# Layer 2's mixer with its depthwise convolution on TensorE and attention on four heads at a time, in eight interleaved steps

## The chip, the cores and the metric

One core of one Trainium2 chip. The metric is the device time of one execution in microseconds (us), the median of three runs.

## The reference

A trunk of two layers on 512 rows of 1024 values, all in f32. Layer 1 (`l = 0`) mixes with a gated MLP and forgetting attention; layer 2 (`l = 1`) with sliding-window attention and a convolution module. Each layer goes on with a mixture of 32 experts and a gated embedding. The change acts on the mixer of layer 2:

```python
# layer 2, a = rmsnorm(h, norm_mix[1])                       a: 512 x 1024
q, k, v, z_d = jnp.split(a @ odd_w_in[0], (512, 640, 768), axis=-1)   # 1792 columns
# attention: 8 query heads, 2 key/value heads of 64, window 128, in blocks of 128 rows
q, k = partial_rope(rmsnorm(q, q_g), pos), partial_rope(rmsnorm(k, k_g), pos)
s = q_block . k_band * 64 ** -0.5          # 128 x 256 scores: the block and the one ahead of it
s = where(in_band & not_pad, s, -inf)
prob = softmax(concat([s, sink]))[..., :-1]
y_c = prob . v_band                                          # 512 x 512
# convolution: GLU, causal depthwise conv over 31 rows, LayerNorm, swish
x, gate = z_d[..., :512], z_d[..., 512:]
d = x * sigmoid(gate)
d = depthwise_conv(d, conv_w[0], width=31)   # d[s, c] = sum_k w[k, c] * x[s - 30 + k, c]
y_d = silu(layernorm(d, conv_ln_g[0], conv_ln_b[0]))
h = h + concat([y_c, y_d]) @ odd_w_out[0]                    # 1024 x 1024
```

## The kernel before

The five engines run programs of their own, tied by semaphores. Weights come in blocks of 1 MB through a ring of 12 slots that SyncE fills as slots come free. In layer 2's mixer `odd_pe` computes q and kv with rows on partitions and the two halves of the conv input with channels on partitions. The 31 taps of the conv are multiply-adds of 512 columns on VectorE for channel blocks 0 and 1; for block 2 and half of block 3 ScalarE scales a shifted copy and GpSimd adds it up. Attention goes through 32 units, one for each head and block of 128 rows: scores (f32 product and a bf16 mask), the largest of each row, the exponential, turning, the product with v. Both heads of a pair lie in 128 partitions, of which the query keeps 64 and has zeros in the rest. The taps of block 3 and the LayerNorm of the conv are interleaved with the units, and all stands ahead of the output projection of 128 products.

Of the kernel before, what the change touches and what calls it, by code (L numbers as in the profile page):

```python
# [72 lines left out]
def build(nc, a, out):  # L73
    with ExitStack() as ctx:
# [31 lines left out]
        yT = area(20, 36).rearrange("p (c s) -> p c s", c=KC)  # L106
# [5 lines left out]
        cin = area(36, 45).rearrange("p (j s) -> p j s", j=4)  # L112
        cacc = area(45, 53).rearrange("p (j s) -> p j s", j=4)
        cacc2 = area(53, 55)
        sgc = area(55, 59).rearrange("p (b s) -> p b s", b=2)
        kv = area(8, 12).rearrange("p (t d) -> p t d", t=NT)
        qT1 = [area(k, k + 8).rearrange("p (j s) -> p j s", j=4) for k in (0, 28)]
        sq1 = area(12, 20)
        qp = area(12, 20).rearrange("p (t d) -> p t d", t=NT)
        y1 = qp  # L120
        kT1 = area(20, 22)
        junk_r = area(22, 23)
        sq_k = area(25, 27)
        cd = cin[:, :, 0:SEQ]
# [58 lines left out]
        tapw = sb("tapw", [P, NT, TAPS])  # L183
        tap_rows = work[0:TAPS, int(36 * KB):int(38 * KB)]

        tap_out = (lng, lnb)
# [3 lines left out]
        qk_ss = sb("qk_ss", [P, 2, 32])  # L190
        stat6 = sb("stat6", [P, NT, 6])
# [9 lines left out]
        most = sb("most", [P, 1], I32)  # L201
        x_rows = nc.dram_tensor("x_rows", [SEQ, D], F32).ap()
# [86 lines left out]
        class Attention:  # L289
# [6 lines left out]
            def __init__(self, layer):  # L296
                self.layer, self.base = layer, layer * len(UNITS)

            def blocks(self, i):

                return range(i + 1) if self.layer == 0 else range(max(i - 1, 0), i + 1)

            def scores(self, pe, u):
                hd, i = UNITS[u]
                ks = self.blocks(i)
                n = P * len(ks)
                S = PS[:, u % 3, 0:n]
                if self.layer == 0:
                    j, q, k = hd // 2, qT[hd % 2], kT[:, hd // 2, :]
                else:  # L310
                    j, q, k = hd % 4, qT1[hd // 4], kT1
                if u >= 3:
                    pe.wait_ge(self.exped, self.base + u - 2)
                pe.matmul(S, q[:, j, P * i:P * (i + 1)], k[:, P * ks[0]:P * (i + 1)],  # L314
                          start=True, stop=False)
                if self.layer == 0:


                    pe.matmul(S, pick[:, hd, :], decay[:, 0:n], start=False, stop=False)
                    m = mask[:, P:2 * P]  # L320
                    S = PS[:, u % 3, n - P:n]
                else:
                    m = mask[:, 2 * P - n:2 * P]
                pe.matmul(S, ident_b[:, :], m, start=False, stop=True).then_inc(self.scored, 1)

            def turn(self, pe, u):
                hd, i = UNITS[u]
                pe.wait_ge(self.exped, self.base + u + 1)
                if u >= 2:
                    pe.wait_ge(self.copied, self.base + u - 1)  # L330
                for x in range(len(self.blocks(i))):
                    last = pe.transpose(PS[:, 3 + u % 2, P * x:P * (x + 1)],  # L332
                                        ebuf[:, u % 2, P * x:P * (x + 1)], ident[:, :])
                last.then_inc(self.turned, 1)

            def values(self, pe, u):
                hd, i = UNITS[u]
                ks = self.blocks(i)
                pe.wait_ge(self.copied, self.base + u + 1)
                if u >= 2:  # L340
                    pe.wait_ge(self.written, self.base + u - 1)
                for x, kb in enumerate(ks):
                    v = zv[:, kb, DH * hd:DH * (hd + 1)] if self.layer == 0 else \
                        kv[:, kb, P + DH * (hd // 4):P + DH * (hd // 4 + 1)]
# [4 lines left out]
            def pe(self, pe, between=None):  # L349
# [3 lines left out]
                for u in range(n + 1):  # L353
# [6 lines left out]
                    if between:  # L360
                        between(u)

            def copy_turned(self, eng, u):

                w = P * len(self.blocks(UNITS[u][1]))
                eng.wait_ge(self.turned, self.base + u + 1)
                if u >= 2:
                    eng.wait_ge(self.summed, self.base + u - 1)
                dst, src = ptbuf[:, u % 2, 0:w], PS[:, 3 + u % 2, 0:w]
                if self.layer == 0:  # L370
                    nc.vector.tensor_copy(dst, src).then_inc(self.copied, 1)
                else:
                    nc.scalar.activation(dst, src, ACT.Copy).then_inc(self.copied, 1)

            def act(self, act, between=None):
                for u, (hd, i) in enumerate(UNITS):
                    n = P * len(self.blocks(i))
                    act.wait_ge(self.maxed, self.base + u + 1)
                    if u >= 2:
                        act.wait_ge(self.turned, self.base + u - 1)  # L380
                    if self.layer == 1:
                        nc.scalar.activation(esink[:, u:u + 1], sinks[:, hd:hd + 1], ACT.Exp,
                                             bias=nmax[:, u:u + 1])
# [3 lines left out]
                    if self.layer == 1 and u >= 1:  # L387
                        self.copy_turned(act, u - 1)
                    if between:
                        between(u)  # L390
                if self.layer == 1:
                    self.copy_turned(act, len(UNITS) - 1)

            def dve(self, dve, chain, y, between=None):
                n = len(UNITS)

                def maxima(u):
                    hd, i = UNITS[u]
                    S = PS[:, u % 3, 0:P * len(self.blocks(i))]
                    dve.wait_ge(self.scored, self.base + u + 1)  # L400
                    if self.layer == 0:
                        nc.vector.tensor_reduce(nmax[:, u:u + 1], S, AX.X, ALU.max,
                                                negate=True).then_inc(self.maxed, 1)
                    else:
                        chain.link(nc.vector.tensor_reduce(rinv[:, u:u + 1], S, AX.X, ALU.max))
                        nc.vector.tensor_scalar(nmax[:, u:u + 1], rinv[:, u:u + 1],
                                                sinks[:, hd:hd + 1], -1.0, ALU.max,
                                                ALU.mult).then_inc(self.maxed, 1)

                maxima(0)  # L410
                for u in range(n + 1):
                    if u + 1 < n:
                        maxima(u + 1)
                    if u < n and self.layer == 0:
                        self.copy_turned(dve, u)
                    if u >= 1:
                        v = u - 1
                        hd, i = UNITS[v]
                        if self.layer == 1:
                            dve.wait_ge(self.exped, self.base + v + 1)  # L420
                            chain.link(nc.vector.tensor_tensor(rsum[:, v:v + 1], rsum[:, v:v + 1],
                                                               esink[:, v:v + 1], ALU.add))
                        chain.link(nc.vector.reciprocal(rinv[:, v:v + 1], rsum[:, v:v + 1]))
                        dve.wait_ge(self.summed, self.base + v + 1)
# [3 lines left out]
                    if between:  # L428
                        between(u)

        att = [Attention(0), Attention(1)]
# [125 lines left out]
        def out_pe(pe, l):  # L557
            n0 = first[f"out{l}"]
            pe.wait_ge(yT_act, Y_ACT[l])
            pe.wait_ge(yT_dve, Y_DVE[l])  # L560
            for x in range(4):
                landed(pe, n0 + x)
            for t in range(NT):
                if t >= 2:
                    pe.wait_ge(h_ready, 3 * NT * l + t - 1)
                for n in range(2):
                    for c in range(KC):
                        last = pe.matmul(PS[:, (2 * t + n) % 4, :], yT[:, c, P * t:P * (t + 1)],  # L568
                                         slot(n0 + 2 * n + c // 4, 4)[:, c % 4, :],
                                         start=(c == 0), stop=(c == KC - 1))  # L570
                    last.then_inc(proj_done, 1)

        def out_dve(dve, l, t):
            for n in range(2):
                dve.wait_ge(proj_done, 8 * l + 2 * t + n + 1)
                part = h[:, t, HALF * n:HALF * (n + 1)]
                nc.vector.tensor_tensor(part, part, PS[:, (2 * t + n) % 4, :],  # L577
                                        ALU.add).then_inc(h_ready if n else out_half, 1)


        Y_ACT, Y_DVE = (4, 4 + 6), (4, 4 + 2)
# [18 lines left out]
        def forget_pe(pe):  # L600
# [3 lines left out]
            for j in range(NT):  # L604
                last = pe.transpose(PS[:, 5, 32 * j:32 * j + TAPS], tap_rows[:, P * j:P * (j + 1)],
                                    ident[0:TAPS, 0:TAPS])
            last.then_inc(taps_done, 1)
# [6 lines left out]
        def even_pe(pe):  # L614
# [52 lines left out]
            att[0].pe(pe)  # L667
# [17 lines left out]
            out_pe(pe, 0)  # L685

        def even_act(act, chain):
# [9 lines left out]
            nc.scalar.activation(tapw[:, :, :], PS[:, 5, 0:NT * 32].rearrange("p (j k) -> p j k", j=NT)[:, :, 0:TAPS],  # L697
# [19 lines left out]
            att[0].act(act)  # L717
            y_act(act, 0, (5, 7, 1, 3))

        Y_ORDER = ((4, 5, 6, 7, 0, 1, 2, 3), (0, 1, 2, 3))  # L720

        def y_act(act, l, cs):
            for c in cs:
                act.wait_ge(y_turned, 8 * l + Y_ORDER[l].index(c) + 1)
                nc.scalar.activation(yT[:, c, :], PS[:, c, :], ACT.Copy).then_inc(yT_act, 1)  # L725

        def y_dve(dve, l, cs):
            for c in cs:
                dve.wait_ge(y_turned, 8 * l + Y_ORDER[l].index(c) + 1)
                nc.vector.tensor_copy(yT[:, c, :], PS[:, c, :]).then_inc(yT_dve, 1)  # L730
# [4 lines left out]
        def even_dve(dve, chain):  # L735
# [57 lines left out]
            att[0].dve(dve, chain, yb)  # L793
# [7 lines left out]
            y_dve(dve, 0, (4, 6, 0, 2))  # L801
# [29 lines left out]
        c_done = sem("c_done")  # L831
        c_sig = sem("c_sig")
        c_glu = sem("c_glu")
        c_conv = sem("c_conv")
# [1206 lines left out]
```

## Time and profile before

| what | value |
|---|---|
| device time, median of 3 runs | 1298.15 us (1295.62 to 1300.28) |
| the profiled execution: its time / its span | 1293.89 us / 1292.1 us |
| busy, share of the span: PE / DVE / ACT / POOL | 84% / 35% / 21% / 15% |
| mean granted clock of TensorE | 0.946 of full speed |
| HBM read / written | 267.95 MB / 23.07 MB |
| chain that ended last: PE / DVE / DMA / the queue of SP | 49% / 15% / 15% / 14% |

PE is TensorE's products, PEld its weight loads (they overlap PE), DVE VectorE, ACT ScalarE, POOL GpSimd, SP SyncE. The chain is followed back from the last instruction to what released each one; busy time off that chain costs nothing by itself. The trace shows one f32 product of the source as two instructions.

### The profile page before, as it was taken

Reading aid. Unit: us, or ns where it says so; the run is one execution under the profiler, and the core shown is the slowest. Engines: PE = TensorE matmul, PEld = TensorE weight load, DVE = VectorE, ACT = ScalarE, POOL = GpSimd, SP = SyncE. Lnnn points to the kernel's source line nnn. Section 1 sums busy time; section 2 is a strip of 40 time slices with the busy share of each in tenths; the row PEclk is TensorE's granted clock in tenths of the full one; section 3 lists DMA queues with packets and bytes.
Section 4 is the critical chain, followed back from the end, with each engine's and each line's share of the span. In section 5 each row is a group of like instructions: output and inputs, shape, how many; then the busy total and the mean of one; then the engine's idle time right before and its main releaser. Section 6 shows DMA issues by size and latency. Waiting matters only on the chain.

```text
span 1292.1 us, 14041 instructions
## 1 busy us (share of the span) xinstructions
PE 1082.9 (84%) x5237; PEld 597.4 (46%) x5237; DVE 457.4 (35%) x990; ACT 268.2 (21%) x611; POOL 195.0 (15%) x185
## 2 busy tenths in 40 slices
PE   6999989993997877888989956879849877787798
PEld 3434457542554444543444524554435544454343
DVE  1031357216321111113425996851363111111242
ACT  3121033102000000004431346651200000000230
POOL 8110030001111111000000474510021111110000
PEclk9999999997999999899999986789969999989999
DMA  9721110005799999986430140000339999999711
GB/s 277 277 82 65 66 65 1 17 1 207 297 417 418 417 417 416 417 338 221 174 130 1 66 162 1 1 1 16 124 145 414 417 418 417 417 416 411 267 42 56
DMA packets 70105, 274.93 MB, mean 213 GB/s; under 512 B 9688, under 2 KB 12888, under 8 KB 52648
## 3 DMA queue, kind: packets, MB, share of 16 engines
q1 hardware_dynamic: 55576, 242.26, 47.4%
q0 software_dynamic: 10080, 17.86, 3.9%
q10 hardware_dynamic: 4400, 14.16, 2.9%
q8 instruction: 30, 0.49, 0.2%
q14 instruction: 19, 0.16, 0.0%
HBM read 267.95 MB, written 23.07 MB: 225 GB/s over the span
## 4 chain that ended last, share of the span: by engine, by line
PE 49%; DVE 15%; DMA 15%; SPq 14%; ACT 3%; issue 3%; ACTq 0%; POOLq 0%; DVEq 0%
SPq L1852 14%; PE psum_banks L635 11%; DMA ring<-in_moe_w_up_dram 10%; PE psum_banks L1724 9%; PE psum_banks L568 9%; PE psum_banks L1429 7%; DVE work L1039 4%; PE psum_banks L1455 4%; DMA ring<-in_moe_w_down_dram 2%; PE psum_banks L314 2%; PE psum_banks L885 1%; PE psum_banks L345 1%; PE psum_banks L859 1%; DMA y_rows<-work,y_row 1%; DMA aT<-x_rows,x_row 1%
## 5 line engine op out<-in xcount | busy, mean ns | idle before, releaser
L1429 PE MATMUL psum_banks<-ring,work 128*64 128x256 f32 x2048 | 248.8, 400 | 63.6 <-DMA ring<-in_moe_w_up_dram 45.1
L1429 PEld LDWEIGHTS psum_banks<-ring,work 128*64 128x64 f32 x2048 | 171.2, 144 | 151.7 <-issue 96.8
L635 PE MATMUL psum_banks<-ring,aT 128*128 128x512 f32 x320 | 140.3, 599 | 1.2 <-DMA ring<-in_even_w_in_dram 1.2
L1455 PE MATMUL psum_banks<-ring,work 128*64 128x512 f32 x512 | 116.9, 598 | 8.5 <-DMA ring<-in_moe_w_down_dram 5.1
L1724 PE MATMUL psum_banks<-ring,aT 128*128 128x512 f32 x256 | 112.9, 599 | 2.9 <-ACT aT L464 2.9
L1391 POOL DMA_INDIRECT aT<-x_rows,x_row x32 | 40.9, 1278 | 481.6 <-PE psum_banks L1380 248.3
L568 PE MATMUL psum_banks<-ring,work 128*128 128x512 f32 x256 | 110.4, 593 | 1.4 <-ACT work L725 1.4
L1472 DVE TENSOR_TENSOR work<-work,psum_banks 128x256 f32<-128x256 f32 x32 | 13.5, 421 | 274.9 <-ACT work L1491 274.8
L635 PEld LDWEIGHTS psum_banks<-ring,aT 128*128 128x128 f32 x320 | 61.2, 193 | 77.8 <-issue 77.8
L1491 ACT ACTIVATE work<-psum_banks 128x256 f32<-128x256 f32 x32 | 12.3, 383 | 365.8 <-PE psum_banks L1429 365.8
L568 PEld LDWEIGHTS psum_banks<-ring,work 128*128 128x128 f32 x256 | 48.5, 190 | 62.3 <-issue 60.3
L1724 PEld LDWEIGHTS psum_banks<-ring,aT 128*128 128x128 f32 x256 | 48.6, 193 | 61.6 <-issue 61.6
L1455 PEld LDWEIGHTS psum_banks<-ring,work 128*64 128x64 f32 x512 | 37.2, 136 | 67.7 <-issue 56.4
L1401 POOL DMA_INDIRECT y_rows<-work,y_row x32 | 32.1, 1004 | 181.2 <-DVE work L1484 181.2
L1484 DVE COPY work<-psum_banks 128x512 f32<-128x512 f32 x32 | 22.1, 691 | 105.2 <-PE psum_banks L1455 105.2
L859 PE MATMUL psum_banks<-aT,ring 128*128 128x512 f32 x128 | 55.3, 592 | 0.0
L314 PE MATMUL psum_banks<-work 128*128 128x256 f32 (+3 forms) x128 | 48.9, 468 | 3.2 <-ACT aT L716 2.5
L445 ACT ACTIVATE work<-h_res 128x1024 f32<-128x1024 f32 x24 | 25.4, 1057 | 122.4 <-DVE h_res L577 100.6
L1039 DVE SCALAR_TENSOR_TENSOR work<-work,tapw 128x512 f32<-128x512 f32 x58 | 48.1, 907 | 0.0
L332 PE MATMUL psum_banks<-ident,aT 128*128 128x128 f32 x136 | 29.7, 308 | 21.2 <-ACT aT L384 21.1
L885 PE MATMUL psum_banks<-ring,aT 128*128 128x512 f32 (+1 forms) x128 | 43.6, 502 | 4.2 <-ACT aT L464 4.2
L1464 DVE TENSOR_TENSOR work<-psum_banks,gffn 128x512 f32<-128x512 f32 x64 | 44.0, 687 | 6.9 <-PE psum_banks L1380 6.5
(266 smaller groups left out, 1207.1 us busy)
## 6 DMA issues: line engine op xcount, KB each, us to landing
ring<-in_moe_w_gate_dram SPq DMA_DIRECT2D x64, 1024.0 KB, 23.5
ring<-in_moe_w_up_dram SPq DMA_DIRECT2D x64, 1024.0 KB, 24.2
ring<-in_moe_w_down_dram SPq DMA_DIRECT2D x64, 1024.0 KB, 24.4
ring<-in_even_w_in_dram SPq DMA_DIRECT2D x10, 1024.0 KB, 17.2
ring<-in_ple_w_gate_dram SPq DMA_DIRECT2D x8, 1024.0 KB, 18.5
work<-y_rows ACTq DMA_DIRECT2D x8, 1024.0 KB, 4.9
ring<-in_odd_w_in_dram SPq DMA_DIRECT2D x7, 1024.0 KB, 11.8
ring<-in_even_w_out_dram SPq DMA_DIRECT2D x4, 1024.0 KB, 13.1
```

The source lines that it names most:

```text
L314: pe.matmul(S, q[:, j, P * i:P * (i + 1)], k[:, P * ks[0]:P * (i + 1)], start=True, stop=False)
L568: last = pe.matmul(PS[:, (2 * t + n) % 4, :], yT[:, c, P * t:P * (t + 1)], slot(n0 + 2 * n + c // 4, 4)[:, c % 4, :], start=(c == 0), stop ...
L635: last = pe.matmul(PS[:, m % 4, :], aT[:, c, P * t:P * (t + 1)], slot(n0 + 2 * b + c // 4, 4)[:, c % 4, :], start=(c == 0), stop=(c == KC ...
L859: last = pe.matmul(PS[:, conv_bank(j, g), :], slot(n0 + 2 * g + c // 4, 4)[:, c % 4, P * j:P * (j + 1)], aT[:, c, :], start=(c == 0), stop ...
L885: last = pe.matmul(PS[:, z1_bank(b, t), 0:w], aT[:, c, P * t:P * (t + 1)], rhs, start=(c == 0), stop=(c == KC - 1))
L1039: chain.step(nc.vector.scalar_tensor_tensor(out=acc, in0=src, scalar=w, in1=acc, op0=ALU.mult, op1=ALU.add))
L1391: nc.gpsimd.indirect_dma_start(out=xg[:, q, :], out_offset=None, in_=x_rows, in_offset=bass.IndirectOffsetOnAxis(ap=x_row[:, g:g + 1], axi ...
L1429: last = pe.matmul(PS[CAP * e:CAP * (e + 1), 4, FE * part:FE * (part + 1)], xT[:, q, c, CAP * e:CAP * (e + 1)], slot(ns[2 * part + e], KC) ...
L1455: last = pe.matmul(PS[CAP * e:CAP * (e + 1), 6 + n, :], hidT[:, q, f, CAP * e:CAP * (e + 1)], slot(ns[4 + e], 2)[:, f, HALF * n:HALF * (n ...
L1464: nc.vector.tensor_tensor(xT[:, q, 4 * b:4 * (b + 1), :], PS[:, 2 + b, :].rearrange("p (c s) -> p c s", c=4), gffn[:, l, 4 * b:4 * (b + 1) ...
L1724: last = pe.matmul(PS[:, m % 4, :], aT[:, c, P * t:P * (t + 1)], slot(ng + 2 * n + c // 4, 4)[:, c % 4, :], start=(c == 0), stop=(c == KC ...
L1852: sp.dma_start(slot(m0 + k, c), a[w][l, e].rearrange(rows_of, p=P)).then_inc(slot_loaded[(m0 + k) % SLOTS], 16)
```

## The change

Layer 2's mixer is written anew. The conv input of each block of 128 channels is stored to DRAM with 30 zeros ahead of each row and read back as four copies, each shifted by one more column and 32 partitions further, for each of four groups of 32 channels. A product of 128 contracted rows (4 shifts x 32 channels) then covers four taps, and eight such products into 32 output partitions cover all 31; the stationary operand is 32 columns of diagonal tap weights that GpSimd builds (`eye4` is four unit matrices of 32 above each other). Attention goes through eight steps of four heads: the keys are held twice, on the upper and lower 64 partitions, so that two heads use a half of the rows each; probabilities are scaled ahead of the turning, and the values' product writes the turned output `yT` itself. Every step also holds the input product of a conv block, its taps, or the mean. The order of the input columns becomes q, kv, gate, a. The output projection starts with the attention half while the LayerNorm of the conv is still under way. At the start of the kernel the taps come by eight small loads in place of one, and zero borders are stored to DRAM. The sums of squares, norm and rotation of q and k cover all rows at once in `odd_dve`.

```diff
         add("odd_q", dense_blocks(odd_w, (ODD_Q,)))
-        add("odd_conv", dense_blocks(odd_w, (ODD_A, ODD_GATE)))
         add("odd_kv", [(kblocks(odd_w, 0, KC, ODD_KV, ODD_KV + 256), KC)])
+        add("odd_gate", dense_blocks(odd_w, (ODD_GATE,)))
+        add("odd_a", dense_blocks(odd_w, (ODD_A,)))
...
+        def taps_pe(pe, j):
+            pe.wait_ge(conv_copied if j else c_glu, j if j else 4)
+            pe.wait_ge(shift_loaded[j % 2], 64 * (j // 2 + 1))
+            pe.wait_ge(taps_ready, 2 * (j + 1))
+            for k in range(8):
+                for g in range(4):
+                    last = pe.matmul(PS[32 * g:32 * (g + 1), 7, :],
+                                     (taps_lo, taps_hi)[k // 4][j % 2][:, k % 4, g, :],
+                                     shifted[j % 2][:, g, 4 * k:4 * k + SEQ], start=(k == 0), stop=(k == 7))
+            last.then_inc(conv_done, 1)
...
+        def band_scores_pe(pe, s):
+            i, f, n, k0 = s // 2, s % 2, band_len(s), k_first(s)
+            if s >= 2:
+                pe.wait_ge(att.exped, FIRST + s - 1)
+            m = mask[:, 2 * P - n:2 * P].unsqueeze(1).to_broadcast([P, 2, n])
+            for e in range(2):
+                pe.matmul(PS[:, 2 * (s % 2) + e, 0:2 * n].rearrange("p (c n) -> p c n", c=2), ident_b[:, :], m,
+                          start=True, stop=False)
+            for c in range(2):
+                for e in range(2):
+                    half = slice(DH * e, DH * (e + 1))
+                    last = pe.matmul(PS[:, 2 * (s % 2) + e, n * c:n * (c + 1)],
+                                     qc[half, 2 * f + c, P * i:P * (i + 1)], kc[half, f, k0:k0 + n],
+                                     start=False, stop=(c == 1))
+            last.then_inc(att.scored, 1)
+        def band_turn_pe(pe, s):
+            n = band_len(s)
+            pe.wait_ge(b_scaled, s + 1)
+            if s >= 1:
+                pe.wait_ge(att.copied, FIRST + s)
+                pe.wait_ge(pt_dve, s)
+            for e in range(2):
+                for k in range(n // P):
+                    for c in range(2):
+                        x = 2 * k + c
+                        last = pe.transpose(PS[:, 4 + e, P * x:P * (x + 1)], eb[s % 2][:, e, c, P * k:P * (k + 1)],
+                                            ident[:, :])
+            last.then_inc(att.turned, 1)
+        def band_values_pe(pe, s):
+            i, f, n, k0 = s // 2, s % 2, band_len(s), k_first(s)
+            pe.wait_ge(att.copied, FIRST + s + 1)
+            pe.wait_ge(pt_dve, s + 1)
+            if f == 0 and i >= 1:
+                pe.wait_ge(att.written, FIRST + i)
+            for k in range(n // P):
+                for e in range(2):
+                    last = pe.matmul(PS[DH * e:DH * (e + 1), 6, 256 * f:256 * (f + 1)],
+                                     kv[:, k0 // P + k, P + DH * f:P + DH * (f + 1)],
+                                     pt[:, s % 2, e, 256 * k:256 * (k + 1)],
+                                     start=(k == 0), stop=(k == n // P - 1))
+            last.then_inc(att.summed, 1)
...
+                pe.wait_ge(*added(0, 4 + t))
                 z1_pe(pe, 0, t)
+                if t < 2:
+                    turn_pe(pe, 3, t + 2)
             landed(pe, first["odd_kv"])
             for t in range(NT):
...
                 z1_pe(pe, 1, t)
...
+            for x in range(2):
+                landed(pe, first["odd_gate"] + x)
+            for j in range(4):
+                pe.wait_ge(z1_copied, j + 1)
+                conv_in_pe(pe, j, "odd_gate", j)
+            pe.wait_ge(k_ready, 1)
+            pe.wait_ge(z1_copied, 2 * NT)
+            for f in range(2):
+                for t in range(NT):
+                    last = pe.transpose(PS[:, 4 + f, P * t:P * (t + 1)],
+                                        kd[:, t, f, :, :].rearrange("p b d -> p (b d)"), ident[:, :])
+                last.then_inc(t1_turned, 1)
+            pe.wait_ge(q_ready, 1)
             for c in range(4):
+                if c:
+                    pe.wait_ge(c_sig, c)
                 for t in range(NT):
...
+                    last = pe.transpose(PS[:, q_bank(c), P * t:P * (t + 1)], zq[:, t, P * c:P * (c + 1)], ident[:, :])
+                last.then_inc(t1_turned, 1)
+            for x in range(2):
+                landed(pe, first["odd_a"] + x)
+            conv_in_pe(pe, 7, "odd_a", 0)
+            pe.wait_ge(c_sig, 4)
+            pe.wait_ge(t1_copied, 6)
+            band_scores_pe(pe, 0)
+            for s in range(BAND):
+                if s + 1 < BAND:
+                    band_scores_pe(pe, s + 1)
+                band_turn_pe(pe, s)
+                if s < 3:
+                    pe.wait_ge(c_glu, s + 1)
+                    conv_in_pe(pe, 7, "odd_a", s + 1)
+                elif s < 7:
+                    taps_pe(pe, s - 3)
+                else:
+                    pe.wait_ge(conv_copied, 4)
+                    mean_pe(pe, yT[1][:, 4:8, :], m_done)
+                band_values_pe(pe, s)
+            n0 = first["out1"]
+            for x in range(4):
+                landed(pe, n0 + x)
+            def part(t, c0, c1):
+                for n in range(2):
+                    for c in range(c0, c1):
+                        last = pe.matmul(PS[:, OUT_BANK[1][t] + n, :], yT[1][:, c, P * t:P * (t + 1)],
+                                         slot(n0 + 2 * n + c // 4, 4)[:, c % 4, :],
+                                         start=(c == 0), stop=(c == KC - 1))
+                    if c1 == KC:
+                        last.then_inc(proj_done, 1)
+            pe.wait_ge(att.exped, FIRST + BAND)
+            pe.wait_ge(att.written, FIRST + NT)
+            part(0, 0, 4)
+            pe.wait_ge(m_sub, 4)
+            pe.wait_ge(m_sq, 4)
+            mean_pe(pe, sq_ln, v_done)
+            part(1, 0, 4)
+            part(2, 0, 4)
+            pe.wait_ge(c_silu, 4)
+            for t in range(3):
+                part(t, 4, KC)
+            pe.wait_ge(h_ready, 3 * NT + 1)
...
+            def exps(s):
+                n = band_len(s)
+                act.wait_ge(att.maxed, FIRST + s + 1)
+                if s >= 2:
+                    act.wait_ge(att.turned, FIRST + s - 1)
+                for e in range(2):
+                    for c in range(2):
+                        x = 4 * s + 2 * e + c
+                        nc.scalar.activation(eb[s % 2][:, e, c, 0:n], PS[:, 2 * (s % 2) + e, n * c:n * (c + 1)], ACT.Exp,
+                                             bias=nmax[:, x:x + 1], accum_out=rsum[:, x:x + 1])
+                nc.scalar.activation(esink[:, 4 * s:4 * s + 4], rinv[:, 4 * s:4 * s + 4], ACT.Exp).then_inc(att.exped, 1)
+            exps(0)
+            for s in range(BAND):
+                act.wait_ge(att.turned, FIRST + s + 1)
+                if s >= 2:
+                    act.wait_ge(att.summed, FIRST + s - 1)
+                n = 2 * band_len(s)
+                nc.scalar.activation(pt[:, s % 2, 0, 0:n], PS[:, 4, 0:n], ACT.Copy).then_inc(att.copied, 1)
+                if s + 1 < BAND:
+                    exps(s + 1)
+                if 3 <= s < 7:
+                    j = s - 3
+                    act.wait_ge(conv_done, j + 1)
+                    nc.scalar.activation(yT[1][:, 4 + j, :], PS[:, 7, :], ACT.Copy).then_inc(conv_copied, 1)
+                if s % 2:
+                    i = s // 2
+                    act.wait_ge(att.summed, FIRST + s + 1)
+                    nc.scalar.activation(yT[1][:, 0:4, P * i:P * (i + 1)], PS[:, 6, :].rearrange("p (c s) -> p c s", c=4),
+                                         ACT.Copy).then_inc(att.written, 1)
...
+                dve.wait_ge(c_done, 4 + j + 1)
+                nc.vector.tensor_tensor(yT[1][:, 4 + j, :], yT[1][:, 4 + j, :], PS[:, 7, :], ALU.mult).then_inc(c_glu, 1)
+            def maxima(s):
+                n, f = band_len(s), s % 2
+                dve.wait_ge(att.scored, FIRST + s + 1)
+                cs = slice(4 * s, 4 * s + 4)
+                chain.link(nc.vector.tensor_reduce(
+                    rinv[:, cs].rearrange("p (e c) -> p e c", e=2),
+                    PS[:, 2 * (s % 2):2 * (s % 2) + 2, 0:2 * n].rearrange("p e (c n) -> p e c n", c=2), AX.X, ALU.max))
+                chain.link(nc.vector.scalar_tensor_tensor(out=nmax[:, cs], in0=rinv[:, cs], scalar=-1.0,
+                                                          in1=nsink[:, 4 * f:4 * f + 4], op0=ALU.mult, op1=ALU.min))
+                nc.vector.tensor_tensor(rinv[:, cs], nmax[:, cs], nsink[:, 4 * f:4 * f + 4],
+                                        ALU.subtract).then_inc(att.maxed, 1)
+            def scale(s):
+                n = band_len(s)
+                cs = slice(4 * s, 4 * s + 4)
+                dve.wait_ge(att.exped, FIRST + s + 1)
+                chain.link(nc.vector.tensor_tensor(rsum[:, cs], rsum[:, cs], esink[:, cs], ALU.add))
+                chain.link(nc.vector.reciprocal(rinv[:, cs], rsum[:, cs]))
+                e = eb[s % 2][:, :, :, 0:n]
+                nc.vector.tensor_tensor(e, e, rinv[:, cs].rearrange("p (e c) -> p e c", e=2).unsqueeze(3)
+                                        .to_broadcast([P, 2, 2, n]), ALU.mult).then_inc(b_scaled, 1)
             glu(0)
...
+            maxima(0)
+            scale(0)
+            for s in range(BAND):
+                if s + 1 < BAND:
+                    maxima(s + 1)
+                dve.wait_ge(att.turned, FIRST + s + 1)
+                if s >= 2:
+                    dve.wait_ge(att.summed, FIRST + s - 1)
+                n = 2 * band_len(s)
+                nc.vector.tensor_copy(pt[:, s % 2, 1, 0:n], PS[:, 5, 0:n]).then_inc(pt_dve, 1)
+                if s + 1 < BAND:
+                    scale(s + 1)
+                if s < 3:
+                    glu(s + 1)
...
+                for x, dst in enumerate((taps_lo, taps_hi)):
+                    nc.gpsimd.tensor_tensor(
+                        dst[j % 2], eye4[:, :].unsqueeze(1).unsqueeze(1).to_broadcast([P, 4, 4, 32]),
+                        tapw[:, 4 * x:4 * (x + 1), j, :].unsqueeze(3).to_broadcast([P, 4, 4, 32]),
+                        ALU.mult).then_inc(taps_ready, 1)
...
+        def shift_sp(sp, j):
+            if j == 1:
+                sp.wait_ge(c_done, 8)
+            if j >= 2:
+                sp.wait_ge(conv_done, j - 1)
+            sp.wait_ge(c_glu, j + 1)
+            sp.dma_start(conv_rows[P * j:P * (j + 1), TAPS - 1:TAPS - 1 + SEQ], yT[1][:, 4 + j, :]).then_inc(conv_stored, 16)
+            sp.wait_ge(conv_stored, 32 + 16 * (j + 1))
+            for r in range(4):
+                sp.dma_start(shifted[j % 2][32 * r:32 * (r + 1), :, :],
+                             conv_rows[P * j:P * (j + 1), r:r + REP].rearrange("(g c) s -> c g s", g=4)
+                             ).then_inc(shift_loaded[j % 2], 16)
...
+                    if l == 1 and n == first["odd_a"] + SLOTS:
+                        shift_sp(sp, 0)
+                        shift_sp(sp, 1)
+                    if l == 1 and n == first["out1"] + SLOTS:
+                        shift_sp(sp, 2)
+                        shift_sp(sp, 3)
```

## Rows read from the trace of the kernel before

**Rows 1.** The chain that ended last, in order of time: start us, us, what.

```profile
342.19 6.93 PE psum_banks L1429 x64
...
612.59 6.87 PE psum_banks L1724 x16
...
659.18 8.80 PE psum_banks L885 x16
...
869.40 55.22 PE psum_banks L568 x128
```

**Rows 2.** Groups by shape, 620 to 860 us: busy us, mean ns, idle before.

```profile
L859 PE MATMUL psum_banks<-aT,ring 128*128 128x512 f32 x128 | 55.3, 592 | 0.0
L1039 DVE SCALAR_TENSOR_TENSOR work<-work,tapw 128x512 f32<-128x512 f32 x58 | 48.1, 907 | 0.0
...
L885 PE MATMUL psum_banks<-ring,aT 128*128 128x512 f32 x64 | 29.8, 624 | 4.2 <-ACT aT L464 4.2
...
L885 PE MATMUL psum_banks<-ring,aT 128*128 128x256 f32 x64 | 14.0, 379 | 0.0
```

**Rows 3.** TensorE's waits, 655 to 925 us: total us, times, longest.

```profile
PE psum_banks L874 <- DVE work L1086: 21.6, 1, 21.6
PE psum_banks L332 <- ACT aT L384: 17.4, 18, 3.9
```

More of the change, by code:

```diff
@@ L386, in act, with dve @@
                                          accum_out=rsum[:, u:u + 1]).then_inc(self.exped, 1)
[L387 to L394, printed above, removed]
+            def dve(self, dve, chain, y):
                 n = len(UNITS)
@@ L413, in dve @@
                         maxima(u + 1)
-                    if u < n and self.layer == 0:
+                    if u < n:
                         self.copy_turned(dve, u)
@@ L602, in forget_pe @@
             pe.wait_ge(const_ready, 2)
[L604 to L607, printed above, removed]
+            pe.transpose(PS[:, 5, 0:P], tap_in, ident[:, :]).then_inc(taps_done, 1)
             for c in range(KC):
@@ L792, in even_dve @@
                 ins.then_inc(g_scaled, 1)
-            att[0].dve(dve, chain, yb)
+            att.dve(dve, chain, yb)
             for g in range(GMLP):
@@ new lines, in odd_act, with rope_dve @@
+                nc.scalar.activation(yT[1][:, 4 + j, :], yT[1][:, 4 + j, :], ACT.Silu, bias=cols[:, CLB + j:CLB + j + 1],
+                                     scale=cols[:, CLG + j:CLG + j + 1]).then_inc(c_silu, 1)
+        def rope_dve(chain, x_, v, heads, done):
+            w = heads * NT
+            x1, x2 = v[:, :, :, 0:8], v[:, :, :, 8:16]
+            cos, sin = (rope[:, k, :, :].unsqueeze(2).to_broadcast([P, NT, heads, 8]) for k in range(2))
+            tm = [rope_tmp[:, k, 0:w, :].rearrange("p (t g) d -> p t g d", t=NT) for k in range(4)]
+            chain.step(nc.vector.tensor_tensor(tm[0], x1, cos, ALU.mult))
+            chain.step(nc.vector.tensor_tensor(tm[1], x2, sin, ALU.mult))
+            chain.step(nc.vector.tensor_tensor(tm[2], x2, cos, ALU.mult))
+            chain.link(nc.vector.tensor_tensor(tm[3], x1, sin, ALU.mult))
+            chain.step(nc.vector.tensor_tensor(x1, tm[0], tm[1], ALU.subtract))
+            ins = nc.vector.tensor_tensor(x2, tm[2], tm[3], ALU.add)
+            if done:
+                ins.then_inc(done, 1)
+            else:
+                chain.link(ins)
@@ new lines, in odd_dve @@
+            dve.wait_ge(m_done, 1)
+            for j in range(4):
+                nc.vector.tensor_tensor(yT[1][:, 4 + j, :], yT[1][:, 4 + j, :], PS[:, 7, :],
+                                        ALU.subtract).then_inc(m_sub, 1)
+            dve.wait_ge(v_root, 1)
+            chain.link(nc.vector.reciprocal(ln_inv, ln_root))
+            dve.wait_ge(m_sq, 4)
+            for j in range(4):
+                nc.vector.tensor_tensor(yT[1][:, 4 + j, :], yT[1][:, 4 + j, :], ln_inv, ALU.mult).then_inc(c_scaled, 1)
@@ L1968, in _ @@
             chain.step(g.memset(eps[:, :], EPS))
+            chain.step(g.memset(zeros[:, :], 0.0))
+            chain.step(g.memset(tap_in, 0.0))
             chain.link(g.memset(ident[:, :], 0.0))
```

533 lines of the change are left out of this document (178 added, 355 removed).

## The prediction

> The profile runs from the first input product of layer 2 at 659.18 us to the end of its output projection at 869.40 + 55.22 = 924.6 us: 265 us [rows 1]. Before the softmax loop VectorE binds this stretch (the 31 taps of two blocks, then the norm and rotation of q and k: TensorE stands idle 21.6 us for it), and inside the loop the round trip from head to head binds [rows 2, 3]. Behind it the experts wait for their weights, so what the mixer saves should reach the end.
>
> After the change TensorE itself should bind. Its work: input projections 55.3 + 29.8 + 14.0 = 99 us, unchanged [rows 2]; output projection 55 us, unchanged, and most of the LayerNorm under it [rows 1]; two sets of means, 16 instructions of 512 columns, 7 us. The taps are 128 products of 512 columns on 32 output partitions. Two halves of the array do run side by side before: 64 instructions of 256 columns took 6.93 us, as long as 16 whole-width ones of 512 took (6.87) [rows 1]. If four quarters do likewise, the 256 instructions cost about 28 us. Turning some 80 blocks for attention, 9 to 18 us, and 32 for the norm, 4 us; scores, masks and values, 15 to 27 us. That makes 217 to 238 us. Waits left: about 5 us for the first blocks of aT, 6 us for the first softmax, 3 us at the loop's end, 8 us inside it, since a step's chain over VectorE and ScalarE (about 8 us) lies under its 7 us of projection or taps and the turning beside it. The detour of the conv input over DRAM has a whole step to land. Sum: 239 to 260 us, likeliest 245, against 265: 20 us less, 1278 us.
>
> The strongest way to the other side: only two column groups overlap, as the trace shows for halves, so the taps take 55 us rather than 28 and the time is about 1306 us.
>
> I predict 1278 us, range 1264 to 1300; faster 0.87, same 0.04, slower 0.09.

## The result, and the profile after

| | kernel before | new kernel |
|---|---|---|
| device time, median of 4 runs | 1299.22 us (1295.62 to 1301.11) | 1253.16 us (1252.23 to 1260.77) |
| span of the profiled execution | 1292.1 us | 1251.6 us |
| first input product of layer 2 to the end of its output projection | 659.18 to 924.62: 265.4 us | 660.41 to 884.37: 224.0 us |
| from there to the end | 367.5 us | 367.2 us |

The ratio is 0.9664, with a 95% interval of 0.9627 to 0.9702. The two spans differ by 40.5 us and the mixer's stretch by 41.4; what lies ahead of it is 1.2 us longer (660.41 against 659.18) and what lies behind it 0.3 shorter. The medians differ by 46 us, and the interval (39 to 48 us) holds both.

The page of the new kernel, span and busy time of the engines:

```profile
span 1251.6 us, 13878 instructions
...
PE 1078.3 (86%) x5406; PEld 577.0 (46%) x5406; DVE 360.2 (29%) x758; ACT 224.4 (18%) x516; POOL 135.0 (11%) x152
```

The chain of the new kernel in the stretch, in order of time (start us, us, what), which answers to [rows 1]. L825 is the q and kv product, L833 the conv input, L844 the taps, L851 a mean, L860 the masks, L865 the scores, L880 the turning of the probabilities, L892 the product with the values, L967 the output projection:

```profile
660.41 8.80 PE psum_banks L825 x16
...
679.06 27.81 PE psum_banks L825 x96
706.87 27.47 PE psum_banks L833 x64
...
779.53 7.00 PE psum_banks L844 x64
786.53 1.01 PE psum_banks L892 x8
787.55 0.54 PE psum_banks L860 x2
788.09 1.06 PE psum_banks L865 x8
789.15 1.03 PE psum_banks L880 x8
790.18 7.00 PE psum_banks L844 x64
...
825.75 7.11 PE psum_banks L967 x16
832.85 3.43 PE psum_banks L851 x8
836.29 48.08 PE psum_banks L967 x112
```

Where VectorE, ScalarE and TensorE took turns in the attention part before, the chain in the steps is now TensorE alone, piece against piece. Only the first softmax and the copy ahead of the output projection still break it. A full step is values 1.01, masks 0.54, scores 1.06, turning 1.03, taps 7.00, 10.65 us in all, and the next begins where it ends. One set of taps, 64 instructions of 512 columns, takes 7.00 us.

Groups by shape, 620 to 900 us (busy us, mean ns, idle before), which answer to [rows 2]:

```profile
L833 PE MATMUL psum_banks<-aT,ring 128*128 128x512 f32 x128 | 55.8, 592 | 0.0
...
L844 PE MATMUL psum_banks<-aT 128*32 128x512 f32 x128 | 14.1, 594 | 0.0
```

TensorE's waits of the new kernel, 640 to 900 us (total us, times, longest), which answer to [rows 3]; the first begins ahead of the stretch:

```profile
PE psum_banks L825 <- ACT aT L434: 4.0, 2, 2.8
PE psum_banks L880 <- DVE work L1124: 3.0, 1, 3.0
...
PE psum_banks L967 <- ACT work L1042: 0.8, 1, 0.8
```

The waits of 21.6 us on the rotation and of 17.4 us on the exponentials are gone. What is left stands elsewhere: 3.0 us for VectorE's scaling in the first softmax, and 0.8 for ScalarE's copy of the last attention output, just ahead of the output projection. Of the 4.0 us on the blocks of aT, 2.8 lie ahead of the stretch and 1.2 in it. The granted clock rose as well. Windows over the attention part, of the kernel before and then of the new one (busy us and instructions of each engine, granted clock, DMA share, GB/s):

```profile
785.00:866.00 81.00, 61.66 (x297) 44.73 (x297) 60.00 (x181) 56.63 (x167) 32.83 (x26) 0.79 0.00 1
```

```profile
743.80:825.70 81.90, 78.18 (x505) 33.37 (x502) 31.55 (x63) 24.49 (x89) 6.16 (x6) 1.00 0.36 93
```

The two are nearly equally long, but the second one also holds the input products of three conv blocks and all the taps. It leaves the second mean and most of the LayerNorm of the conv to the output projection, which the first one does not.

### The profile page after: what moved, and what is told of

Read it like the earlier page. It is cut to its first block, busy times and chain, and to the rows that moved or that the text cites. A ratio compares the mean times of both kernels' runs of the same rounds, so it can differ in the third digit from the quotient of the medians.

```text
span 1251.6 us, 13878 instructions
## 1 busy us (share of the span) xinstructions
PE 1078.3 (86%) x5406; PEld 577.0 (46%) x5406; DVE 360.2 (29%) x758; ACT 224.4 (18%) x516; POOL 135.0 (11%) x152
## 4 chain that ended last, share of the span: by engine, by line
PE 59%; DMA 15%; SPq 15%; DVE 5%; ACT 3%; issue 2%; ACTq 0%; POOLq 0%; DVEq 0%
SPq L1881 14%; PE psum_banks L601 11%; DMA ring<-in_moe_w_up_dram 10%; PE psum_banks L1743 9%; PE psum_banks L1448 7%; PE psum_banks L538 4%; PE psum_banks L967 4%; PE psum_banks L833 4%; PE psum_banks L1474 4%; PE psum_banks L825 3%; PE psum_banks L844 2%; DMA ring<-in_moe_w_down_dram 2%; PE psum_banks L513 1%; PE psum_banks L317 1%; DMA y_rows<-work,y_row 1%
## 5 line engine op out<-in xcount | busy, mean ns | idle before, releaser
L1448 PE MATMUL psum_banks<-ring,work 128*64 128x256 f32 x2048 | 245.4, 396 | 66.4 <-DMA ring<-in_moe_w_up_dram 45.7
L967 PE MATMUL psum_banks<-ring,work 128*128 128x512 f32 x128 | 55.3, 593 | 0.8 <-ACT work L1042 0.8
L538 PE MATMUL psum_banks<-ring,work 128*128 128x512 f32 x128 | 55.2, 593 | 0.7 <-ACT work L691 0.7
L833 PE MATMUL psum_banks<-aT,ring 128*128 128x512 f32 x128 | 55.8, 592 | 0.0
L825 PE MATMUL psum_banks<-ring,aT 128*128 128x512 f32 (+1 forms) x128 | 43.6, 502 | 4.0 <-ACT aT L434 4.0
L1399 PE MATMUL psum_banks<-ident,aT 128*128 128x128 f32 x256 | 41.6, 289 | 5.6 <-DMA aT<-x_rows,x_row 5.6
L513 PE MATMUL psum_banks<-ident,work 128*128 128x128 f32 x192 | 26.9, 290 | 16.6 <-DVE work L472 13.0
L1514 ACT ACTIVATE work<-psum_banks 128x512 f32<-128x512 f32 x32 | 19.1, 597 | 120.6 <-PE psum_banks L1474 120.6
```

The source lines that it names most:

```text
L538: last = pe.matmul(PS[:, OUT_BANK[0][t] + n, :], yT[0][:, c, P * t:P * (t + 1)], slot(n0 + 2 * n + c // 4, 4)[:, c % 4, :], start=(c == 0) ...
L825: last = pe.matmul(PS[:, 4 * b + t, 0:w], aT[:, c, P * t:P * (t + 1)], rhs, start=(c == 0), stop=(c == KC - 1))
L833: last = pe.matmul(PS[:, bank, :], slot(n0 + c // 4, 4)[:, c % 4, P * j:P * (j + 1)], aT[:, c, :], start=(c == 0), stop=(c == KC - 1))
L967: last = pe.matmul(PS[:, OUT_BANK[1][t] + n, :], yT[1][:, c, P * t:P * (t + 1)], slot(n0 + 2 * n + c // 4, 4)[:, c % 4, :], start=(c == 0) ...
L1399: last = pe.transpose(PS[:, 2 + b, P * c:P * (c + 1)], xg[:, q, P * (4 * b + c):P * (4 * b + c + 1)], ident[:, :])
L1448: last = pe.matmul(PS[CAP * e:CAP * (e + 1), 4, FE * part:FE * (part + 1)], xT[:, q, c, CAP * e:CAP * (e + 1)], slot(ns[2 * part + e], KC) ...
```

## What held VectorE up in the kernel before

The timeline of the kernel before, inside the rotation of q (start us, us, what). L1142 is GpSimd's add of one tap, L1072 the product with the gain, L1081 to L1084 belong to the rotation:

```profile
762.09 1.79 POOL L1142 TENSOR_TENSOR work<-work,lng 128x512 f32<-128x512 f32 x1
762.79 1.63 DVE L1072 TENSOR_TENSOR work<-work,gq 128x512 f32<-128x512 f32 x1
...
764.02 1.53 POOL L1142 TENSOR_TENSOR work<-work,lnb 128x512 f32<-128x512 f32 x1
764.46 1.17 DVE L1081 TENSOR_TENSOR work<-work,rope_sb 128x64 f32<-128x64 f32 x1
765.55 0.21 DVE L1082 TENSOR_TENSOR work<-work,rope_sb 128x64 f32<-128x64 f32 x1
...
765.69 1.34 POOL L1142 TENSOR_TENSOR work<-work,lng 128x512 f32<-128x512 f32 x1
765.83 1.28 DVE L1084 TENSOR_TENSOR work<-work,rope_sb 128x64 f32<-128x64 f32 x1
```

L1081 and L1082 are the same operation of 64 elements. The one that starts while a GpSimd add is running takes 1.17 us and ends (765.63) just behind the add's end (765.55); the one that starts as the add ends takes 0.21. L1084 waits for the next add in the same way (767.11 behind 767.03). The new kernel, whose GpSimd is idle there, needs 0.22 us for each:

```profile
710.33 0.22 DVE L1061 TENSOR_TENSOR work<-work,rope_sb 128x64 f32<-128x64 f32 x1
```

An operation that takes its tensor from PSUM is not held. Here is one add in the attention part, with the largest score of each row (L405, from PSUM) and a sum of one element (L421, both inputs from SBUF):

```profile
795.00 1.45 POOL L1142 TENSOR_TENSOR work<-work,lng 128x512 f32<-128x512 f32 x1 [0.22 <-ACT lng L962]
795.25 0.41 DVE L405 TENSOR_REDUCE rinv<-psum_banks 128x1 f32<-128x256 f32 x1
...
795.83 0.64 DVE L421 TENSOR_TENSOR rsum<-rsum,esink 128x1 f32<-128x1 f32 x1
```

L405 takes its usual 0.41 us inside the add. The sum of one element takes 0.64 and ends at 796.47, behind the add's end at 796.45.

By the Trainium skill (SBUF — State Buffer, Who interferes with whom) "A DVE instruction with two SBUF inputs contends with a GpSimd instruction that reads SBUF", and by the same section the ports that both share are an exclusive lock, where the order of issue decides who is blocked. The ends in this timeline agree, and both kinds read two operands from SBUF.

## The experiments

Stretch means, as above, the time from the first input product of layer 2 to the end of its output projection. In three runs the first 16 instructions of the stretch took 7.1 us in place of 8.8, with no edit near them, so stretches are good to about 2 us. These three are the runs that leave taps out. The values that reach the router change in them, experts get more than their 64 rows, and the program's rounds for late rows run for most of the time, so that the kernel takes 8946 to 8971 us; there only the stretch can be compared.

### GpSimd's taps cut in the kernel before

```diff
+                w = SEQ if n in (0, TAPS) else 8
-                nc.scalar.activation(tap_out[n % 2][:, :], cin[:, j, k:k + SEQ], ACT.Copy,
+                nc.scalar.activation(tap_out[n % 2][:, 0:w], cin[:, j, k:k + w], ACT.Copy,
...
-                        ins = nc.gpsimd.tensor_tensor(acc, acc, tap_out[n % 2][:, :], ALU.add)
+                        ins = nc.gpsimd.tensor_tensor(acc[:, 0:8], acc[:, 0:8], tap_out[n % 2][:, 0:8], ALU.add)
```

> The kernel before, with the taps that ScalarE scales and GpSimd adds (block 2 and half of block 3) cut to 8 of their 512 columns; all instructions and waits stay, most of these taps' sums are left out. VectorE's own taps are whole. Theory: in the kernel before, VectorE was held up by GpSimd: while GpSimd adds run, a VectorE tap takes 1.11 us of its stretch in place of 0.66, three rotation operations of 64 elements take 1.2 us in place of 0.2, and a sum of one element 0.44 in place of 0.15. Without that, block 1 gives back about 9 us, the rotation 12, so TensorE's wait of 21.6 us goes, and the loop gives back 8: about 28 us less, 1271 us, with the stretch from the first input product of layer 2 to the end of its output projection at about 237 us in place of 265. Rival: what binds VectorE is the number of its own taps and operations, GpSimd only fills its own time: 0 to 5 us less, 1295 us or more. Since the routing to the experts may shift, the stretch of the mixer decides.

The edit shortens two things at once: ScalarE's scaled copies and GpSimd's adds of them. Chain and groups of this run, in which lines behind the edit have a number one higher (L1040 is L1039 of the kernel before, L1073 is L1072, L1082 is L1081):

```profile
665.60 7.11 PE psum_banks L885 x16
...
843.45 57.63 PE psum_banks L568 x128
```

```profile
L1040 DVE SCALAR_TENSOR_TENSOR work<-work,tapw 128x512 f32<-128x512 f32 x58 | 39.0, 749 | 0.0
...
L421 DVE TENSOR_TENSOR rsum<-rsum,esink 128x1 f32<-128x1 f32 x32 | 7.4, 231 | 0.0
...
L1073 DVE TENSOR_TENSOR work<-work,gq 128x512 f32<-128x512 f32 x4 | 2.8, 692 | 0.1
...
L1082 DVE TENSOR_TENSOR work<-work,rope_sb 128x64 f32<-128x64 f32 x4 | 0.9, 225 | 0.1
```

The stretch is 901.1 - 665.6 = 235.5 us, 30 less. VectorE's 58 taps are all there and take 39.0 us in place of 48.1; the product with the gain falls from 1638 to 692 ns, the rotation from 1172 to 225, the sum of one element from 436 to 231 (150 were expected). The largest score of each row, read from PSUM, keeps its 416 ns (415 here). TensorE's wait for the rotation is gone. Ahead of the attention loop the gain is 24 us; there VectorE was the chain but for 0.6 us, and its delays ended with GpSimd's adds and not with ScalarE's copies. The loop gives back another 8, and how these divide between the quieter GpSimd and the quieter ScalarE was not measured. The output projection takes 2.4 us more. The rival, by which VectorE's own count of operations binds, expected 0 to 5 us and falls.

### All taps cut in the kernel before

```diff
-            for k in range(k0, k1):
+            for k in range(k0, min(k1, 2)):
...
-                    acc, src, w = cacc[:, 3, :], cin[:, 3, k:k + SEQ], tapw[:, 3, k:k + 1]
+                    n = 8 if u else SEQ
+                    acc, src, w = cacc[:, 3, 0:n], cin[:, 3, k:k + n], tapw[:, 3, k:k + 1]
```

(on top of the edit above)

> The kernel before with nearly all tap work left out: as the run with GpSimd's taps cut to 8 columns, and VectorE keeps only 2 of 31 taps in blocks 0 and 1, and 8 columns of its taps of block 3. Projections, norms, attention and the order of the work stay. Theory: with GpSimd quiet TensorE's projections already bind ahead of the loop, so only the 15 taps in the loop (0.66 us each) come off on top: about 10 us below the run with GpSimd's taps cut, 1261 us, the mixer's stretch 227 us. The new kernel without its taps would stand at 224 - 28 = 196 us; the rest, about 30 us, would be the attention's own: 32 units against 8 steps. Rival 1: VectorE's own number of taps binds: about 1295 us with GpSimd's part cut and about 25 us less with all cut. Rival 2: taps are the whole of the gain: the mixer's stretch falls to about 196 us here too, 1229 us.

```profile
661.32 7.10 PE psum_banks L885 x16
...
832.32 57.55 PE psum_banks L568 x128
```

The stretch is 228.6 us, 7 below the run before. So nearly all the taps together cost the kernel before 37 us of its stretch, 30 of which go with the part of GpSimd and ScalarE. The rival by which the taps are the whole of the gain expected 196 us and falls.

### Taps cut in the new kernel

```diff
-            for k in range(8):
+            for k in range(1):
                 for g in range(4):
...
-                                     shifted[j % 2][:, g, 4 * k:4 * k + SEQ], start=(k == 0), stop=(k == 7))
+                                     shifted[j % 2][:, g, 4 * k:4 * k + SEQ], start=True, stop=True)
```

> The new kernel with one of the eight tap products for each group of channels left in, so 28 of 31 taps are left out; all else stays. The routing to the experts may shift, so the stretch from the first input product of layer 2 to the end of its output projection decides; it is 224 us in the new kernel, and 229 us in the kernel before without its taps. Theory: TensorE is relieved of 4 x 6.1 = 24 us, but the attention steps that held taps then lack their cover and wait for the chain over VectorE and ScalarE, about 6.5 us a step against 3.6 of TensorE's own attention work and 0.9 of the taps left: about 2 to 3 us come back in each of four steps. Stretch 208 to 212 us, and attention in eight steps is then worth some 20 us of its own against the 32 units. Rival: taps cost TensorE their full time and hide nothing: 200 us.

Its chain, and a row of TensorE's timeline:

```profile
657.34 7.11 PE psum_banks L825 x16
...
822.75 48.08 PE psum_banks L967 x112
```

```profile
794.90 1.93 PE L844 MATMUL psum_banks<-work,lng 128*32 128x512 f32 x8 [6.85 <-issue]
```

The stretch is 870.8 - 657.3 = 213.5 us, in a single run: taking 24 us of work from TensorE gave back only 10.5. It is slightly more than the theory's 208 to 212, since one thing was not foreseen. With the steps this short TensorE stands for 6.85 us before the taps of block 2, whose shifted copies were issued only from 787.68 us on and take 4.8 us to land. In the whole kernel it never waits for them. The rest is the steps' lost cover, and behind the long wait a lower clock: 0.50 was granted while the 8 tap instructions ran. Against the kernel before without taps (228.6), attention in eight steps and what goes with it is worth 15 us by these stretches, and some 22 (an estimate) if the wait of 6.85 us, which the whole kernel does not have, is taken out.

### The interleaving undone in the new kernel

```diff
             conv_in_pe(pe, 7, "odd_a", 0)
+            for x in range(3):
+                pe.wait_ge(c_glu, x + 1)
+                conv_in_pe(pe, 7, "odd_a", x + 1)
...
-                if s < 3:
-                    pe.wait_ge(c_glu, s + 1)
-                    conv_in_pe(pe, 7, "odd_a", s + 1)
-                elif s < 7:
-                    taps_pe(pe, s - 3)
-                else:
-                    pe.wait_ge(conv_copied, 4)
-                    mean_pe(pe, yT[1][:, 4:8, :], m_done)
                 band_values_pe(pe, s)
+            for j in range(4):
+                taps_pe(pe, j)
+            pe.wait_ge(conv_copied, 4)
+            mean_pe(pe, yT[1][:, 4:8, :], m_done)
```

The copies of the taps on ScalarE and the `glu` calls on VectorE move with them.

> The new kernel with the interleaving undone: the input products of conv blocks 1 to 3 stand ahead of the eight attention steps, the taps and the mean behind them, on all engines that take part. The same operations on each. Theory: a step alone is bound by its chain over VectorE and ScalarE, about 6.5 us from one set of maxima to the next for the six full steps and 4.5 for the others, some 48 us, where TensorE's part and its wait are 31 us; with the waits for the one bank between the conv products, 17 to 24 us more: 1274 us, the mixer's stretch 244 us in place of 224. Rival: the chain is as short as TensorE's own work in a step, so the place of the filler doesn't matter: at most 5 us more, 1258 us.

It took 1278.07 us (1274.54 to 1278.35), 0.9859 of the kernel before (0.9828 to 0.9890), so 25 us more than the new kernel by the two ratios; the stretch is 908.4 - 657.6 = 250.8 us, 27 more. The theory's 17 to 24 us was a little short. One step of its chain (L880 the turning, L1021 the exponentials, L1122 the scaling):

```profile
791.56 1.11 PE psum_banks L880 x8
...
793.18 1.93 ACT work L1021 x8
...
795.65 1.24 DVE work L1122
...
796.93 1.11 PE psum_banks L880 x8
```

A bare step takes 5.37 us from turning to turning, over ScalarE's exponentials and VectorE's scaling, where TensorE's own part is 3.65. The eight steps take 46.6 us (765.00 to 811.61), about 17 more than their attention work and its first wait in the new kernel. Most of the other 10 us are waits for the single bank, between conv products and between taps. Ahead of the third set of taps, that of block 2 again, TensorE stood for 2.2 us, 1.6 of them after the bank was free, and the set then took 8.80 us in place of 7.12 at a granted clock of 0.81.

### The order of the tap products swapped in the new kernel

```diff
-            for k in range(8):
-                for g in range(4):
+            for g in range(4):
+                for k in range(8):
```

> The new kernel with the two loops of the tap products swapped: all eight products of one group of 32 output columns stand behind each other, and the four groups follow. The same 128 products, the same sums. Theory: the 28 us for the taps (four times 7.0) come from consecutive products in four different column groups running side by side; swapped, the products run one after another, each 0.86 us like a product of full width, so each set takes about 27.5 us, 82 us more in all, about 1335 us, and the 64 instructions of one set stand at about 0.43 us each in place of 0.11. Rival 1: a product with 32 output columns is short by itself, and the order changes nothing: 1253 us. Rival 2: the chain over VectorE and ScalarE sets the steps and gives cover for part of it: well under 60 us more.

It took 1311.91 us in a single run, the stretch 286.0 us, 62 more than the new kernel. Its chain and the timeline of TensorE at a border between two groups:

```profile
777.51 22.52 PE psum_banks L844 x64
```

```profile
777.44 3.62 PE L844 MATMUL psum_banks<-work,lng 128*32 128x512 f32 x8
780.90 2.31 PE L844 MATMUL psum_banks<-work,lnb 128*32 128x512 f32 x5
782.62 0.62 PE L844 MATMUL psum_banks<-work,lng 128*32 128x512 f32 x1
783.05 0.59 PE L844 MATMUL psum_banks<-work,lnb 128*32 128x512 f32 x1
783.08 0.59 PE L844 MATMUL psum_banks<-work,lng 128*32 128x512 f32 x1
```

The same products take 22.52 us a set and not 7.00, and 4 x 15.5 = 62 us is the whole difference. A set takes less than the 27.5 us that was expected: within a group the starts are 0.43 us apart (8 instructions in 3.46 us), but at a border the last products of one group (`lnb`) and the first of the next (`lng`) start in pairs. So the overlap is one of neighbours in the program's order, and the rival, a 32-column product that is short by itself, falls.

### The LayerNorm finished ahead of the output projection

```diff
-            part(0, 0, 4)
             pe.wait_ge(m_sub, 4)
             pe.wait_ge(m_sq, 4)
             mean_pe(pe, sq_ln, v_done)
-            part(1, 0, 4)
-            part(2, 0, 4)
             pe.wait_ge(c_silu, 4)
             for t in range(3):
-                part(t, 4, KC)
+                part(t, 0, KC)
```

> The new kernel with the LayerNorm of the conv finished ahead of the output projection, in place of under its attention half. The same operations. Theory: the chain of subtraction, squares, mean, root, reciprocal of 3.4 us, product and swish then stands bare, some 12 us after the first mean, and TensorE restarts at a lower granted clock: 12 to 16 us more, about 1266 us, the stretch 238 us in place of 224. Rival: the chain is short beside what TensorE has queued, and the early start of the projection is worth little: at most 4 us more, 1257 us.

It took 1269.07 us (1267.56 to 1271.14), 0.9800 of the kernel before (0.9772 to 0.9828), 16 us above the new kernel by the medians and 18 by the two ratios. Chain and waits:

```profile
841.34 57.70 PE psum_banks L967 x128
```

```profile
PE psum_banks L967 <- ACT work L1048: 7.9, 1, 7.9
...
PE psum_banks L851 <- ACT work L1043: 2.9, 1, 2.9
```

The stretch is 238.3 us, 14 more, as the theory had it. TensorE waits 2.9 us for the squares and 7.9 for the swish. The clock does the rest: the mean between the two takes 5.38 us in place of 3.43 at a granted clock of 0.68, and the projection 57.70 in place of 55.19.

## Why the prediction was wrong

The forecast was 1278 us, 20 less than before, with a range of 1264 to 1300; the new kernel took 1253.16, 46 us less by the medians and 41 by the two profiles. The direction was right, the size was half. In the stretch from layer 2's first input product to the end of its output projection the forecast was 245 us against 265, and 224 was measured: 21 of the 25 us of the miss. The rest is that the medians moved by more than the profiles.

**What binds before: right, with half of its cause missed.** The forecast took VectorE as the limit ahead of the attention loop and the round trips inside it. But it read VectorE's times as the price of its own taps. With the kernel before unchanged except that the taps which ScalarE scales and GpSimd adds were cut to 8 of 512 columns, the stretch fell from 265.4 to 235.5 us, though VectorE kept every tap of its own. Some 24 us of it lie ahead of the attention loop, where VectorE was the chain; the other part lies in the loop, where ScalarE's shorter copies may have helped too. GpSimd's adds block those VectorE operations that read two operands from SBUF: one operation of the rotation, 64 elements wide, took 1.17 us when it began inside an add and 0.21 when it began at an add's end. This did not upset the sum, which started from the measured 265 us, but it is the larger part of why there was so much to gain.

**The work left for TensorE: nearly right.** The forecast put 217 to 238 us and reckoned with 223; TensorE's pieces in the stretch add up to 219, with the scores of the second step counted in, which ran under the first softmax. The input products took 98.4 us (forecast 99), the output projection 55.2 (55), the means 6.9 (7), the taps 28.0 (28), the turning of q, k and the probabilities 10.0 (9 to 18), the transposes of the norm inside the stretch 1.8 (4), scores, masks and values 18.7 (15 to 27).

**The waits: the step that failed.** The forecast added 22 us of them; TensorE waited about 5. For the first blocks of aT it put 5 us and 1.2 fell in the stretch; for the first softmax 6, measured 3.0; at the loop's end 3, measured 0.8; inside the eight steps 8, measured none. It had itself found that a step's chain over VectorE and ScalarE lies under the products beside it, and then still charged a microsecond for each step. Here the covered chain cost nothing, and no fixed cost of a step appears beside it: a full step is 10.65 us, the sum of its TensorE pieces. These 17 us and the 4 of work forecast in excess are the 21 us by which the stretch was missed (245 against 224). The range inherited the error: even with the least work that it allowed, 217 us, the 22 us of waits kept the sum at 239.

**The four quarters of the array: right, and needed.** 64 instructions on four groups of 32 output columns took 7.00 us, against 6.87 for 16 of full width, so four run in the time of one. With the same products in the order of one group after another a set took 22.5 us and the stretch 286.0 us, 21 more than in the kernel before; the whole kernel took 1311.91 us in a single run. The feared case, two groups at a time and 1306 us, did not come. The Trainium skill (TensorEngine Tiling (Array Packing), Key Properties) says that different tiles can load weights and multiply in parallel; the trace agrees for four column tiles with 3.9 x.

**The cover of the steps: right.** With the conv products moved ahead of the attention steps and the taps behind them, the same work took 27 us more of the stretch, and 1278.07 us in all. Without cover a step took 5.37 us, bound by ScalarE and VectorE, and TensorE's part of it is 3.65. About 17 of the 27 us are in the eight steps; most of the others are waits for the one bank that the conv products and the taps share.

**The LayerNorm under the projection: right.** With it finished ahead of the projection, the stretch grew by 14 us to 238.3. TensorE waited 10.8 us for the chain of the LayerNorm, and the mean and the projection took 4.5 us more at a lower granted clock.

**The detour over DRAM: right.** In the new kernel TensorE never waited for the shifted copies. The cover for them is thin: when most of the tap products were left out, TensorE stood 6.85 us before the taps of the third block, and with the taps moved behind the attention steps it stood before the same ones for 1.6 us longer than for the bank.

**What the mixer saves reaches the end: right.** From the end of layer 2's output projection to the end of the kernel it is 367.2 us, and it was 367.5.

**The main cause of the gain.** The stretch became 41.4 us shorter for two reasons of like size: the convolution's taps went from VectorE, ScalarE and GpSimd to TensorE, and attention took a form with less to do and to wait for. The taps account for 26 us by this count: with nearly all of them left out, the kernel before shrinks by 36.8 us (265.4 to 228.6), 30 of them with the part of GpSimd and ScalarE, and the new one by 10.5 (224.0 to 213.5, a single run), where the taps are 28 us of TensorE work that also covers the attention steps. The other 15 us (228.6 against 213.5) are the attention's form: eight steps for 32 units, keys held twice in place of zero-padded queries, values that come out turned, and the early start of the output projection. The split is not sharp, since the new kernel without its taps has a wait of 6.85 us for a set of shifted copies that the whole kernel does not have. Without that wait the split would be some 19.5 us for the taps and 22 for the attention's form (an estimate from the same stretches). How the parts of the attention's form share theirs was not measured one by one; undoing only the early start costs 14 us in the full kernel, where it hides work that the kernel before hid in its loop.

## What to carry to other kernels

Before a slow VectorE is taken for an overloaded one, see whether its two-operand operations end where GpSimd's end; taking GpSimd's work away can free more than taking VectorE's own (30 us against 7 here). A depthwise convolution fits TensorE if its small products are issued in turn to the four column groups of the array, and it then serves as cover for the softmax chain beside it. When the sum for the new form is written, charge a wait only where a chain is longer than what lies over it: with 8 us added over the steps out of caution, the waits came to 22 us where 5 were measured.

## What the runs showed of the hardware that was not expected

- VectorE's operations with two SBUF inputs stand still while a GpSimd add runs: 58 taps of 512 columns took 48.1 us of busy time beside whole GpSimd adds and 39.0 beside short ones. It shows as a longer operation and not as idle time. The order of start decides: an add that began 0.02 us behind one of VectorE's products (at 762.09 us, L1066 at 762.07) took 1.79 us where others took 1.32 to 1.34.
- The overlap of column groups hangs on neighbours in program order: 7.00 us for 64 instructions in turn, 22.52 for the same ones group by group, and even then products at the borders of groups started in pairs.
- TensorE's clock follows its waits: granted 0.79 of full speed on average in the attention part of the kernel before, where it was busy for 61.66 of 81 us, and 1.00 in that of the new one, busy for 78.18 of 81.9. Just before the output projection 16 transposes took 3.69 us in the kernel before, at a granted clock of 0.51, the lower level of 1.2 GHz, shortly after TensorE had stood idle for 3.9 us; 16 of the same form took 1.75 us in the new one at 1.00, which is 2.4 GHz.
